# Reordering VectorE, ScalarE, GpSimd and TensorE work at three places of an eight-core hybrid decoder layer

## The edit

Three places are reordered. (1) At the own keys' turn, ScalarE's sigmoid itself counts the HF0 bank free; the two `forget` steps of VectorE go between and behind the cuts of FV, a `weigh_heads` and `norm_heads` between and behind the last cut; GpSimd makes the first keys' `rstd_of_heads` ahead of the two memsets in `blank_levels` and the second behind them; TensorE takes `turn(TURNS)` ahead of the tokens' turn and splits `job(FV, 1)` around that. (2) At the second pass's head, ScalarE and VectorE make the probabilities' cuts of step 1 ahead of tile SECOND+2's, and half of `half(HF, 1, 1)` moves behind three scores. (3) At its last step and in the tail, probabilities' cuts 4 and 5 go ahead, `finish` and `gated` go later, and one projection step and the mix's turn move on TensorE. Amounts of work are the same. The bank-ring table `USES` follows the new order.

```diff
@@ -606,8 +606,8 @@
     ff_hi, ff_ready, lb_step, lb_act = (sem(n) for n in ("ff_hi", "ff_ready", "lb_step", "lb_act"))
     x_squared, ss_step, rstd_done = (sem(n) for n in ("x_squared", "ss_step", "rstd_done"))
     x_tok_in = [sem(f"x_tok_in{k}") for k in range(OWN + 1)]
-    squared, sig_done, f_sig, f_step, weighed, head_sums, head_rstd, normed_done, turn_hi = (sem(n) for n in (
-        "squared_heads", "sig_done", "f_sig", "f_step", "weighed", "head_sums", "head_rstd", "normed_done", "turn_hi"))
+    squared, sig_done, f_step, weighed, head_sums, head_rstd, normed_done, turn_hi = (sem(n) for n in (
+        "squared_heads", "sig_done", "f_step", "weighed", "head_sums", "head_rstd", "normed_done", "turn_hi"))
     turn_ready, turn_out, g_step, gate_read = (sem(n) for n in ("turn_ready", "turn_out", "g_step", "gate_read"))
     gl_dve, gl_act, gl_pe = (sem(n) for n in ("gl_dve", "gl_act", "gl_pe"))
 
@@ -739,9 +739,9 @@
         within.keeps(pool)
         for n in range(OWN):
             rstd_of_heads(FQ, n)
+        rstd_of_heads(FK, 0)
         within.blank_levels(pool)
-        for n in range(OWN):
-            rstd_of_heads(FK, n)
+        rstd_of_heads(FK, 1)
         token_rstd(OWN)
         for n in range(OWN, TT):
             h, part = part_of(n)
@@ -817,17 +817,18 @@
         cut_hi(nc, act, c, FK, (2, 3))
         copy_turn(0)
         square_x(OWN)
-        sigmoid(HF0, 0, within.f_tok[:, 0], f_sig, 0)
-        sigmoid(HF0, 1, within.f_tok[:, 1], f_sig, 1)
+        for n in range(OWN):
+            act.wait_ge(c.acc_free, JOB[(HF0, n)])
+            sigmoid(HF0, n, within.f_tok[:, n], c.acc_free, n)
         act.wait_ge(c.dve_made, 9)
         nc.scalar.copy(ff_hi_at, c.ff).then_inc(ff_hi, 1)
         cut_hi(nc, act, c, FV)
         copy_turn(1)
         for n in range(OWN):
             square_heads(FK, n)
+        tiles.cut_hi(act, c, OWN)
+        copy_turn(TURNS)
         within.copy_turned(act, OWN)
-        copy_turn(TURNS)
-        tiles.cut_hi(act, c, OWN)
         within.copy_turned(act, OWN + 1)
         within.act_logs(act, 0)
         for n in range(OWN, TT):
@@ -882,9 +883,9 @@
 
         def forget(n):
             dst = within.f_tok[:, n]
-            dve.wait_ge(f_sig, n + 1)
-            nc.vector.tensor_tensor(dst, dst, c.one_less[:], ALU.mult).then_inc(c.acc_free, 1)
             dve.wait_ge(c.acc_free, JOB[(HF0, n)] + 1)
+            nc.vector.tensor_tensor(dst, dst, c.one_less[:], ALU.mult).then_inc(f_step, 1)
+            dve.wait_ge(f_step, 2 * n + 1)
             nc.vector.tensor_tensor(dst, dst, c.lb[:], ALU.add).then_inc(f_step, 1)
 
         def inputs(n):
@@ -1001,19 +1002,21 @@
         norm_heads(FQ, 1)
         cut_lo(nc, dve, c, FK, (2, 3))
         low_turn(0)
-        forget(0)
-        forget(1)
         dve.wait_ge(ff_hi, 1)
         nc.vector.tensor_tensor(ff_lo_at, c.ff, ff_hi_at.bitcast(F32), ALU.subtract).then_inc(ff_ready, 1)
-        cut_lo(nc, dve, c, FV)
-        low_turn(1)
+        cut_lo(nc, dve, c, FV, (0, 1))
+        forget(0)
+        cut_lo(nc, dve, c, FV, (2,))
         weigh_heads(FK, 0)
+        cut_lo(nc, dve, c, FV, (3,))
         norm_heads(FK, 0)
         weigh_heads(FK, 1)
+        forget(1)
+        low_turn(1)
+        tiles.cut_lo(dve, OWN)
         norm_heads(FK, 1)
+        low_turn(TURNS)
         value(0)
-        tiles.cut_lo(dve, OWN)
-        low_turn(TURNS)
         value(1)
         for n in range(OWN, TT):
             h, part = part_of(n)
@@ -1101,10 +1104,12 @@
                 turn(1)
         pe.wait_ge(ff_ready, 1)
         job(FV, 0)
-        pe.wait_ge(f_step, OWN)
+        turn(TURNS)
+        job(FV, 1, range(DT // 2))
+        pe.wait_ge(f_step, 2)
         within.turn_tokens(pe, OWN)
-        turn(TURNS)
-        job(FV, 1)
+        job(FV, 1, range(DT // 2, DT))
+        pe.wait_ge(f_step, 4)
         within.turn_tokens(pe, OWN + 1)
         for n in range(OWN, LAST):
             h, part = part_of(n)
@@ -1147,8 +1152,8 @@
 QUARTERS = [(t, k) for k in range(CW) for t in range(OWN)]
 USES = [(kind, h, r) for h in range(FH - 1) for kind in ("score", "turn") for r in range(PIECES)]
 USES += [("mix", 0, 0), ("score", FH - 1, 0), ("score", FH - 1, 1), ("mix", 0, 1)] + [("score", FH - 1, r) for r in range(2, PIECES)]
-USES += [("turn", FH - 1, k) for k in range(4)] + [("mix", 0, 2)] + [("turn", FH - 1, k) for k in range(4, PIECES)]
-USES += [("mix", 0, 3), ("mix", 0, 4)] + [("quarter", 0, j) for j in range(len(QUARTERS))]
+USES += [("turn", FH - 1, k) for k in range(PIECES)]
+USES += [("mix", 0, j) for j in (2, 3, 4)] + [("quarter", 0, j) for j in range(len(QUARTERS))]
 USE = {use: i for i, use in enumerate(USES)}
 
 
@@ -1417,7 +1422,7 @@
         forget(0)
         for s in range(EARLIER):
             h = s // 2
-            if 1 <= s < EARLIER - 1:
+            if 2 <= s < EARLIER - 1:
                 tiles.cut_hi(act, c, SECOND + s + 1)
             if s % 2 == 0:
                 if h >= 1:
@@ -1431,25 +1436,25 @@
                 probs(h, 0)
                 exponent(s - 1)
                 probs(h, 1)
-                if s == 0:
-                    forget(1)
-                else:
+                if s > 0:
                     high_logs(s)
             else:
                 high_probs(h, 0, 1)
+                forget(s)
                 if s == 1:
+                    tiles.cut_hi(act, c, SECOND + 2)
                     exponent(0)
-                else:
-                    forget(s)
                 high_probs(h, 2, 3)
                 log_forget(s)
                 if s == EARLIER - 1:
                     cut_hi(nc, act, c, OUT0, (0, 1))
+                    high_probs(h, 4, 5)
                 if s > 1:
                     exponent(s - 1)
                 if s == EARLIER - 1:
                     cut_hi(nc, act, c, OUT0, (2,))
-                high_probs(h, 4, 5)
+                else:
+                    high_probs(h, 4, 5)
                 high_logs(s)
         h = FH - 1
         high_mix(0)
@@ -1464,11 +1469,11 @@
         probs(h, 1)
         square_heads(0)
         high_probs(h, 0, 1)
+        high_probs(h, 2, 3)
         square_heads(1)
-        high_probs(h, 2, 3)
+        high_probs(h, 4, 5)
+        high_mix(2)
         cut_hi(nc, act, c, OUT1, (0,))
-        high_mix(2)
-        high_probs(h, 4, 5)
         cut_hi(nc, act, c, OUT1, (1,))
         copy_out(h)
         high_mix(3)
@@ -1648,42 +1653,40 @@
                 score(h, 5)
                 carry_total(s)
             else:
-                if s == 1:
-                    tiles.cut_lo(dve, SECOND + 2)
                 low_probs(h, 0, 1)
                 if more and s > 1:
                     tiles.cut_lo(dve, SECOND + s + 1)
                 forget(s)
+                if s == 1:
+                    tiles.cut_lo(dve, SECOND + 2)
                 low_probs(h, 2, 3)
                 if s == EARLIER - 1:
                     cut_lo(nc, dve, c, OUT0, (0,))
+                if s == EARLIER - 1:
+                    low_probs(h, 4, 5)
                 inputs(s)
+                carry_total(s)
                 if s == EARLIER - 1:
-                    cut_lo(nc, dve, c, OUT0, (1,))
+                    cut_lo(nc, dve, c, OUT0, (1, 2))
                 else:
-                    carry_total(s)
-                low_probs(h, 4, 5)
-                if s == EARLIER - 1:
-                    carry_total(s)
-                    cut_lo(nc, dve, c, OUT0, (2,))
+                    low_probs(h, 4, 5)
         h = FH - 1
         low_mix(0)
         score(h, 0, 1, 2)
         low_mix(1)
-        score(h, 3)
+        score(h, 3, 4, 5)
+        newer_state()
         finish(h - 1)
-        score(h, 4, 5)
-        newer_state()
-        cut_lo(nc, dve, c, OUT0, (3,))
         low_probs(h, 0, 1)
         sum_heads(0)
+        cut_lo(nc, dve, c, OUT0, (3,))
+        low_probs(h, 2, 3)
         gated(0)
         sum_heads(1)
-        low_probs(h, 2, 3)
+        low_probs(h, 4, 5)
         low_mix(2)
+        gated(1)
         cut_lo(nc, dve, c, OUT1, (0,))
-        low_probs(h, 4, 5)
-        gated(1)
         cut_lo(nc, dve, c, OUT1, (1,))
         low_mix(3)
         finish(h)
@@ -1717,7 +1720,7 @@
 
     @block.tensor
     def _(pe):
-        def half(g, s, i):
+        def half(g, s, i, quarter=None):
 
             if s < EARLIER:
                 if i == 0 and s >= 1:
@@ -1725,8 +1728,10 @@
                 elif i == 0:
                     pe.wait_ge(c.acc_free, len(JOBS))
                 ds = range(DT // 2) if i == 0 else range(DT // 2, DT)
+                if quarter is not None:
+                    ds = ds[quarter * (DT // 4):(quarter + 1) * (DT // 4)]
                 m = tiles.product(pe, c, acc[0 if g == HF else 1][:], g, SECOND + s, s == 0 and g == HF, ds)
-                if i == 1:
+                if ds[-1] == DT - 1:
                     m.then_inc(c.f_ready if g == HF else c.i_ready, 1)
 
         def sums(s):
@@ -1929,8 +1934,9 @@
```

(14 more changed lines are left out.)

## The computation

```python
h = rms_norm(x, norm1_w)
hq, hf, hi, hg, fq, fk, fv, ff = jnp.split(h @ w_in, SPLIT_POINTS, axis=-1)  # 7 groups of 512 columns and 8 gate columns
# HGRN2, 4 heads of 128: f = lb + (1-lb)*sigmoid(hf); S_t = diag(f_t) S_{t-1} + (1-f_t) i_t^T; o_t = S_t^T q_t
o_a = rms_norm(o) * silu(hg)
# FoX, 8 heads of 64: softmax(q_t.k_s + sum of log_sigmoid(ff) from s to t, causal) v, with q and k normed by head
x = x + concat([o_a, o_b]) @ w_out
x = x + relu(rms_norm(x, norm2_w) @ w_up)**2 @ w_down
```

## Baseline

| | before |
|---|---|
| time, median | 760.2 us |
| the profiled execution's own time | 762.48 us |
| its span, slowest core (7) | 760.8 us |
| span of the eight cores | 755.3 to 760.8 us |
| TensorE busy | 734.8 us (97%) |
| VectorE busy | 450.2 us (59%) |
| ScalarE busy | 397.1 us (52%) |
| GpSimd busy | 160.7 us (21%) |
| granted TensorE clock, mean of core 7 | 0.993 |

### Its profile

How to read it: one execution, slowest core, us unless ns; L and a number is a source line. 1 busy time by engine, 2 the same in 40 slices (tenths; PEclk the granted TensorE clock), 3 DMA queues, 4 the chain that set the end, 5 groups by cost and what they waited for, 6 DMA issues and landing times.

```text
span 760.8 us, 11379 instructions; the slowest of 8 cores (755.3 to 760.8 us)
## 1 busy us (share of the span) xinstructions
PE 734.8 (97%) x4397; PEld 642.2 (84%) x4397; DVE 450.2 (59%) x720; ACT 397.1 (52%) x589; POOL 160.7 (21%) x201
## 2 busy tenths in 40 slices
PE   5999899999999998999999999998999999999998
PEld 4888799999989877788888888887789999988996
DVE  4788446766675574554656445465867667654531
ACT  4665444443533363766657575657544656544430
POOL 1112347625252301232231313231400000000000
PEclk9999899999999999999999999999999999999999
DMA  8975585564656495537507150615236577646511
GB/s 238 277 236 166 126 244 139 153 157 133 149 137 147 96 290 185 153 86 260 152 29 211 52 152 29 180 40 188 92 96 207 171 271 229 227 134 216 162 62 55
DMA packets 57829, 120.32 MB, mean 158 GB/s; under 512 B 4016, under 2 KB 32944, under 8 KB 55856
## 3 DMA queue, kind: packets, MB, share of 16 engines
q1 hardware_dynamic: 57776, 119.59, 54.2%
HBM read 104.83 MB, written 14.75 MB: 157 GB/s over the span
## 4 chain that ended last, share of the span: by engine, by line
PE 79%; DMA 7%; DVE 7%; SPq 2%; POOL 2%; issue 2%; ACT 1%; DVEq 0%; ACTq 0%
PE banks L116 17%; PE banks L118 17%; PE banks L117 17%; PE banks L1896 4%; PE banks L1895 4%; PE banks L1893 4%; PE banks L1794 2%; DVE w_lo L266 2%; PE banks L1808 2%; DMA r_spare<-in_weights 2%; DMA raw<-in_weights 2%; PE banks L535 2%; PE banks L1815 2%; PE banks L1761 2%; PE banks L1782 2%
## 5 line engine op out<-in xcount | busy, mean ns | idle before, releaser
L116 PE MATMUL banks<-w_hi,x_hi 128*128 128x512 f32 (+1 forms) x632 | 226.9, 359 | 0.2 <-DVE w_lo L266 0.2
L118 PE MATMUL banks<-w_hi,x_lo 128*128 128x512 f32 (+1 forms) x632 | 222.6, 352 | 0.0
L117 PE MATMUL banks<-w_lo,x_hi 128*128 128x512 f32 (+1 forms) x632 | 222.3, 352 | 0.0
L118 PEld LDWEIGHTS banks<-w_hi,x_lo 128*128 128x128 f32 x632 | 120.2, 190 | 17.2
L116 PEld LDWEIGHTS banks<-w_hi,x_hi 128*128 128x128 f32 x632 | 120.6, 191 | 16.2 <-issue 0.6
L117 PEld LDWEIGHTS banks<-w_lo,x_hi 128*128 128x128 f32 x632 | 120.6, 191 | 15.4
L261 DVE TENSOR_TENSOR w_lo<-raw,w_hi 128x1024 fp32r<-128x1024 f32 x48 | 56.9, 1221 | 23.3 <-ACT w_hi L246 23.0
L246 ACT CAST w_hi<-raw 128x1024 fp32r<-128x1024 f32 x48 | 48.1, 1047 | 24.9 <-DMA raw<-in_weights 13.9
L318 DVE TENSOR_TENSOR x_lo<-x_raw,x_hi 128x1024 fp32r<-128x1024 f32 (+1 forms) x34 | 46.6, 1370 | 12.5 <-ACT x_hi L313 12.5
L313 ACT CAST x_hi<-x_raw 128x1024 fp32r<-128x1024 f32 (+1 forms) x34 | 33.8, 994 | 28.5 <-PE banks L118 22.3
L251 ACT ACTIVATE w_hi<-raw,w 128x512 fp32r<-128x512 f32 x56 | 36.8, 717 | 19.1 <-DMA raw<-in_weights 14.9
(11 more groups left out here) (248 smaller groups left out, 1604.2 us busy)
## 6 DMA issues: line engine op xcount, KB each, us to landing
raw<-in_weights SPq DMA_DIRECT2D x100, 512.0 KB, 5.5
x_raw<-in_x_t SPq DMA_DIRECT2D x30, 512.0 KB, 6.6
p_x_tok<-in_x_tok SPq DMA_DIRECT2D x16, 512.0 KB, 7.5
keys<-p_turned SPq DMA_DIRECT2D x16, 512.0 KB, 4.2
a_cb<-gate_sums SPq DMA_DIRECT2D x8, 1024.0 KB, 7.6
kst<-keys SPq DMA_DIRECT2D x14, 512.0 KB, 6.7
values<-p_v_stage SPq DMA_DIRECT2D x16, 256.0 KB, 4.0
a_v_raw<-values SPq DMA_DIRECT2D x4, 1024.0 KB, 10.7
```

What stands on the lines that cost most here:

```text
L116: nc.tensor.matmul(out, l_hi, r_hi, start=first, stop=False)
L117: nc.tensor.matmul(out, l_hi, r_lo, start=False, stop=False)
L118: return nc.tensor.matmul(out, l_lo, r_hi, start=False, stop=last)
```

## Measured

Run time went down by 1.4%.

| | before | after |
|---|---|---|
| time, median | 760.2 us in the two runs of the front (761.91 over all) | 750.98 us |
| ratio | | 0.9862, 95% interval 0.9839 to 0.9885 |
| span of the profiled execution, slowest core | 760.8 us | 747.6 us |
| spans of the eight cores | 755.3 to 760.8 us | 744.0 to 747.6 us |
| mean of the eight spans | 757.6 us | 745.6 us |

The kernel became 1.4% faster. In some executions the cores of a die run at a lower clock and take up to 12% longer; the ratios, and the mean core spans given beside them, leave these executions out. The instruction work is the same, so TensorE's lower busy time is matmuls that ran at full clock: core 7 had lost 5.1 us to the lower clock before. The slowest core is core 7 before and core 1 after.

A forecast was written before the change was run, and what follows sets the result against it. TensorE, busy 97% of the span, was taken to bound the kernel, so only its idle time and clock could come back. The terms 2 + 1.5 + 1.2 + 2 + 0.5 = 7.2 us gave 753.0 us, between 749.5 and 757.5.

The forecast's parts named there:

- Own keys' turn, stall: Where TensorE waits 3.7 us for the normed first keys: root ahead of two memsets gives back some 2 us.
- FV's late low part and the keys: At the own keys' turn: FV's product waits about 1 us for its low part, the turn about 1 us more.
- The clock there: Behind the own keys' stall, 4 us at 1.2 GHz lose 2 us; a shorter stall may avoid it, 1.5 us counted.
- The second pass's head: Start of the second pass: shorter waits for low probabilities and exponentials, 1.2 us counted, 0.5 of it for the exponentials.
- The last step: Second pass, 2.2 us wait before the last values: goes nearly whole, cuts directly behind their transposes, 2 us counted.
- Further into the tail: Later gating shortens the 1.8 us wait, finish ahead of the first cuts makes a new one of about 0.5; net 0.5.
- The strongest way to the other side: FV's late cut and second query store hold ScalarE and the next tile's cut, 3 us more each, tail gives nothing; near 762.

## Looking back

### Why the prediction of 753.0 us was right, and which of its terms were mis-sized

The main cause of the 1.4% is that TensorE waits less where VectorE, ScalarE and GpSimd feed it, 8.1 us less on the mean core, and that it no longer falls to half clock behind its stalls, which gives another 3.8 us. The time fell from 760.2 to 750.98 us. The range, 749.5 to 757.5 us, held it. The sum, 7.2 us, was too small: the two medians differ by 9.2 us, the ratio 0.9862 makes 10.5 us, and the mean core gained 12.0.

- **What bounds the kernel.** The prediction counted only TensorE's idle time and clock. That holds: over the windows from 60 to 580 us the fall in waits (8.1 us) and in clock loss (3.8 us) makes 11.9 us, and the mean of the core spans fell by 12.0 us.
- **Own keys' turn, stall: counted 2 us, measured 2.7.** TensorE's idle time from 60 to 97 us fell from a mean of 3.9 to 1.2 us. The prediction laid the whole stall of 3.7 us, in which TensorE waits for the first normed keys, to GpSimd's two memsets ahead of their root, and held VectorE's new order to be a cost. In fact the memsets made only 1.4 us of it: with GpSimd's order alone changed the stall was 2.3 us and no gain could be measured. VectorE's weighing of the heads, which now stands ahead of FV's last cut, and TensorE's order take it from 2.3 to 0.8. With GpSimd's order put back in the changed kernel the stall grew to 4.5 us and 5.4 us of the gain went. So both halves of the reordering are needed. The forecast that FV's late low part and the keys would cost about 1 us each was too pessimistic in the mean: the first cost 0 to 1.4 us a core, 0.5 in the mean, and the second about 0.8 us.
- **The clock there: counted 1.5 us, measured 2.6.** Before, all eight cores ran at 1.2 instead of 2.4 GHz for some 3.4 or 6.8 us behind the stall, which cost 1.7 or 3.4 us, 2.6 in the mean. The step read one core's window of 4 us as the whole stretch, and then discounted it. After the change no core falls. With the own keys' turn alone changed, the mean core gained 4.5 us and the time 3.4 us (ratio 0.9955), and no core fell there.
- **The clock in the last step: not in the sum, 0.9 us.** The prediction looked at the slowest core alone, which has no fall behind the 2.2 us wait. Cores 2, 3, 5 and 6 of the trace before do, 1.7 us each. This is the step that failed: a clock fall that strikes some cores and not others was read from one of them. The remaining 0.4 us of clock are cores 1 and 7, at the end of the first pass and behind a DMA wait.
- **The second pass's head: counted 1.2, measured 1.4.** The waits of 0.5 and 0.9 us are both gone; with the head alone changed, on another chip, the ratio was 0.998.
- **The last step: counted 2 us, measured 1.1.** The 2.2 us wait is gone, but TensorE waits 1.1 us before the next sums for GpSimd's low part of the logs, which takes 2.59 us where it took 1.47: 1.5 us of it now lie beside two cuts of VectorE, where before it was 0.3 us beside one. At 1.47 us it would have ended at 522.6, and TensorE's work ahead of the sums ends at 522.7 (an estimate from the rows of this trace), so GpSimd's longer instruction makes the whole new wait. It wasn't foreseen.

Before, GpSimd's instruction:

```profile
532.72 1.47 POOL L1306 TENSOR_TENSOR a_lnf_lo<-a_lnf,a_lnf_hi 128x512 fp32r<-128x512 f32 x1 [4.12 <-ACT a_lnf_hi L1366]
```

After, it and VectorE's cuts, core 1:

```profile
521.16 2.59 POOL L1311 TENSOR_TENSOR a_lnf_lo<-a_lnf,a_lnf_hi 128x512 fp32r<-128x512 f32 x1 [0.84 <-ACT a_lnf_hi L1371]
...
520.28 2.34 DVE L261 TENSOR_TENSOR w_lo<-raw,w_hi 128x1024 fp32r<-128x1024 f32 x2
```

- **Further into the tail: counted 0.5, measured 2.0, the term that was mis-sized most.** The wait of 1.8 us is 0.3 and one of 0.5 is gone. The new wait of about 0.5 us that `finish` ahead of the first cuts was to make didn't come. Before, its last instruction (128x128) took 1.40 us beside GpSimd's cut of the values; moved behind the state's update it takes 0.29, since GpSimd is done by then. With the last step and the tail alone changed the ratio was 0.9942, 4.4 us.

The last instruction of `finish`, before, with GpSimd's cut of the values:

```profile
539.19 1.40 DVE L1552 TENSOR_TENSOR fox<-fox,a_recip 128x128 f32<-128x128 f32 x1
...
538.05 2.39 POOL L1294 TENSOR_TENSOR a_vcat<-a_v_raw,a_vcat 128x1024 fp32r<-128x1024 f32 x1
```

After, core 1:

```profile
533.72 0.29 DVE L1557 TENSOR_TENSOR fox<-fox,a_recip 128x128 f32<-128x128 f32 x1
...
527.61 2.40 POOL L1299 TENSOR_TENSOR a_vcat<-a_v_raw,a_vcat 128x1024 fp32r<-128x1024 f32 x1
```

The Trainium skill's page SBUF — State Buffer, section Who interferes with whom, says that a VectorE instruction with two SBUF inputs contends with a GpSimd instruction that reads SBUF. The rows above agree with it in both directions: VectorE's 128x128 instruction took 1.40 us beside GpSimd's and 0.29 apart, and GpSimd's 128x512 took 2.59 us with 1.5 us beside VectorE's cuts and 1.47 with 0.3.

- **The strongest way to the other side** was that FV's late cut and the second query store, with the token load behind it, hold ScalarE. It didn't come. The load was issued at 82.84 us (75.27 before), yet the square that needs it started at 89.06 us, directly behind the logs: ScalarE had waited for the tokens' transposes anyway. No TensorE wait follows.
- **The sum.** Counted 2 + 1.5 + 1.2 + 2 + 0.5 = 7.2 us; measured on the mean core 2.7 + 2.6 + 1.4 + 1.1 + 2.0 = 9.8, with 0.9 for the last step's clock, and 1.2 us (11.9 less the rest) of waits and clock between these places that differ from core to core. That this last part belongs to the change isn't shown: such waits, at the end of the first pass and for the keys' DMA, still stood on some cores with one place alone changed. Part of the prediction's hit is luck, as the last step was counted 0.9 us too high and its clock 0.9 us too low.

The three places' gains measured one by one, 3.4, 1.5 and 4.4 us, make 9.3 us against 10.5 for the whole, the same within their intervals. What stays open: why the same stall brings a lower clock on one core and not on the next. With the turn and the head changed and the tail as before, the time couldn't be told on a chip whose cores ran mostly at mean granted clocks of 0.94 to 0.99.

### What to carry to other kernels

Ahead of a stall of the bounding engine, look on the helping engines for work that nobody waits for yet, such as a memset, and put the one that is waited for in front; then check whether the other engines' order lets it be used, since here GpSimd's half of the reordering alone gave no gain that could be told. Ask also which two helpers will then run side by side: here GpSimd's instruction of 1.47 us became 2.59 and made a new wait of 1.1 us. Read the granted clock behind each stall on every core: the slowest core decides, and it need not be one that shows the fall in the trace at hand. When several small stalls go, judge each part by its own wait and by the mean core as well as by the time: the turn's 4.5 us on the mean core stood beside 3.4 us of time with an interval from 0.5 to 6.3.

### What the runs showed of the hardware

The fall to half clock depends on the stall's length only in part. Behind the own keys' turn, 3.7 to 4.5 us of stall brought it on 8 of 8 cores in three kernels (before, the tail alone changed, and GpSimd's order put back), 2.3 us on 4 of 8 (GpSimd's order alone changed), and 0.8 us on none of 8 in two kernels (after, and the turn alone changed). In the last step 2.2 us brought it on 4 of 8 before, on 4 of 8 with the turn alone changed and on 3 of 8 with GpSimd's order alone, not on the same cores; the tail's wait of 1.8 us brought it on none in these three kernels. It cost 1.7 or 3.4 us a core, that is 3.4 or 6.8 us at 1.2 GHz.

The mean granted clocks of all the executions behind the ratios bear this out. A core's mean was 0.999 or more in 78 of 80 cases after, in 24 of 56 with the turn alone changed and in 7 of 48 with GpSimd's order alone, but in none of 144 before, none of 32 with the tail alone changed and none of 32 with GpSimd's order put back. With GpSimd's order alone fewer cores kept full clock than in its trace (3 of 8). Before, the mean of one and the same core (3) went from 0.991 to 0.998 between executions, so which core falls changes from one to the next.

A slower TensorE can hide a stall. On the other chip, with the head alone changed, TensorE's mean granted clock was 0.81 to 0.90 from 60 to 75 us, and the wait for the normed keys, 3.7 us in the trace of before, was 0 to 1.1 us on seven cores and 2.3 us on the eighth; only the eighth fell to half clock behind it.

The Trainium skill's page TensorE: Matmul & The Clock Gate, section What's actually happening, says that the clock is set by how busy the engine has been recently. The falls behind stalls, and their absence once these are short, agree with it.

GpSimd's root was slower when VectorE cut weights beside it: its raising to a power took 2.02 instead of 1.64 us and the addition ahead of it 0.64 instead of 0.20, together 0.8 us, as much as the 0.78 us that are still waited for the normed keys.
